# The last eight pieces of two projections by token halves, with statistic, root, residual and store for each half

### What is the reference?

```
h = x + rmsnorm(token_mixer(rmsnorm(x, ln_mix_pre)), ln_mix_post)   # mixer ends in mix @ w_out
y = h + rmsnorm(conv_ffn(rmsnorm(h, ln_ffn_pre)), ln_ffn_post)      # ffn ends in act @ w_down
# x, h, y: 256 tokens x 2048, float32; w_out 2048 x 2048, w_up 2048 x 11264, w_down 5632 x 2048
# rmsnorm(v, gain) = v / sqrt(mean(v*v over 2048) + 1e-6) * gain, a statistic of each token
```

### What does the change do?

For the last eight pieces of the last column block of the output and of the down projection, the products of token half 0 with all eight come first and then those of half 1 (`by_token_tile`); a piece counts as used when half 1 has used it. Statistic, root and residual are done for each half by itself. ScalarE runs a Sqrt on a dummy value at the fifth piece of the last block of the output projection. The unused matmuls are 8, and not 14, and the transposes of half 0 of the first column block stand ahead of them. The first piece of the up projection waits for two parts at a time, and the transposes of the second column block come behind it. On VectorE the low parts of five pieces of the up projection move behind the first residuals. The result is stored in eight DMAs of 256 KB.

```diff
...
 AHEAD = 6
+WARM = 8
 BATCHES = 2
...
             for j in range(NJ):
-                for b in range(2):
-                    sp.wait_ge(s("y_ready"), 2 * j + b + 1)
-                    sp.dma_start(out[:, j, b * 1024:(b + 1) * 1024], res[:, j, b * 1024:(b + 1) * 1024]
+                for c in range(NB):
+                    sp.wait_ge(s("y_ready"), NB * j + c + 1)
+                    sp.dma_start(out[:, j, c * 512:(c + 1) * 512], res[:, j, c * 512:(c + 1) * 512]
                                  ).then_inc(out_done, 16)
-            sp.wait_ge(out_done, 64)
+            sp.wait_ge(out_done, 16 * NJ * NB)
...
-            def out_squares(c):
-                for j in range(NJ):
+            def out_squares(c, tokens):
+                for j in tokens:
                     if j == 0:
...
+            def mixer_root(j):
+                act_e.wait_ge(s("row_inv"), j + 2)
+                nc.scalar.activation(stat[:, 0, j:j + 1], stat[:, 0, j:j + 1], ACT.Sqrt).then_inc(s("row_root"), 1)
...
                 for r in range(16):
+                    if c == NB - 1 and r == 16 - AHEAD:
+                        out_squares(c, (0,))
                     split(IN_GROUPS + c, AHEAD + r)
...
                     if c and r == 2:
-                        out_squares(c - 1)
+                        out_squares(c - 1, range(NJ))
+                    if c == NB - 1 and r == 4:
+                        nc.scalar.activation(mark[:, 3:4], ones[:, 0:1], ACT.Sqrt)
+                    if c == NB - 1 and r == 17 - AHEAD:
+                        mixer_root(0)
             split(UG, AHEAD)
-            out_squares(NB - 1)
-            act_e.wait_ge(s("row_inv"), 2)
-            nc.scalar.activation(stat[:, 0, :], stat[:, 0, :], ACT.Sqrt).then_inc(s("row_root"), 1)
+            out_squares(NB - 1, (1,))
+            mixer_root(1)
...
             hidden_hi(0)
+            slots(UG, 1, 2)
             hidden_hi(1)
-            slots(UG, 1, 3)
+            slots(UG, 2, 5)
             hidden_hi(2)
-            slots(UG, 3, 5)
+            slots(UG, 5, 8)
             hidden_hi(3)
-            slots(UG, 5, 8)
+            slots(UG, 8, 9)
             act_e.wait_ge(s("h_ready"), NJ * NB)
...
                 nc.scalar.activation(hsq[:, j, :], res[:, j, :], ACT.Square, accum_out=stat[:, 1, j:j + 1]).then_inc(s("h_sq"), 1)
-            slots(UG, 8, 13)
-            act_e.wait_ge(s("row_inv"), 3)
+            slots(UG, 9, 13)
+            act_e.wait_ge(s("row_inv"), 4)
             nc.scalar.activation(stat[:, 1, :], stat[:, 1, :], ACT.Sqrt).then_inc(s("row_root"), 1)
...
-            def down_squares(c):
-                for j in range(NJ):
+            def down_squares(c, tokens):
+                for j in tokens:
                     if j == 0:
...
             act_e.dma_start(down_gain[:, :], post_gains[1, :, :]).then_inc(s("down_gain_in"), 16)
-            act_e.wait_ge(s("row_root"), 3)
+            act_e.wait_ge(s("row_root"), 4)
             nc.scalar.activation(stat[:, 0, :], stat[:, 1, :], ACT.Sqrt)
...
                 if c and r == 0:
-                    down_squares(c - 1)
-            down_squares(NB - 1)
-            act_e.wait_ge(s("row_inv"), 4)
-            nc.scalar.activation(stat[:, 2, :], stat[:, 2, :], ACT.Sqrt).then_inc(s("row_root"), 1)
+                    down_squares(c - 1, range(NJ))
+            for j in range(NJ):
+                down_squares(NB - 1, (j,))
+                act_e.wait_ge(s("row_inv"), j + 5)
+                nc.scalar.activation(stat[:, 2, j:j + 1], stat[:, 2, j:j + 1], ACT.Sqrt).then_inc(s("row_root"), 1)
...
-            def hidden(c):
-                for j in range(NJ):
-                    residual(mixo, 0, j, c * 512, (c + 1) * 512, "h_ready")
+            def hidden(j, c):
+                residual(mixo, 0, j, c * 512, (c + 1) * 512, "h_ready")
+            def mixer_stat(j):
+                dve.wait_ge(s("m_sq"), NJ * (NB - 1) + j + 1)
+                step(V.tensor_reduce(stat[:, 0, j:j + 1], ssq[:, 0, j:j + 1, :], mybir.AxisListType.X, ALU.add))
+                inverse(stat[:, 0, j:j + 1])
+                out_tile(NB - 1, j)
...
             for c in range(NB):
-                for r in range(16):
+                for r in range(16 if c < NB - 1 else 18 - AHEAD):
+                    if c == NB - 1 and r == 16 - AHEAD:
+                        mixer_stat(0)
                     split(IN_GROUPS + c, AHEAD + r)
...
                         out_tile(c - 1, r - 2)
-            split(UG, AHEAD)
-            out_tile(NB - 1, 0)
-            dve.wait_ge(s("m_sq"), NJ * NB)
-            step(V.tensor_reduce(stat[:, 0, :], ssq[:, 0, :, :], mybir.AxisListType.X, ALU.add))
-            inverse(stat[:, 0, :])
-            out_tile(NB - 1, 1)
             dve.wait_ge(s("x_tok_in"), 16)
             dve.wait_ge(s("row_root"), 2)
+            dve.wait_ge(s("m_evac"), NJ * NB - 1)
+            for c in range(NB):
+                hidden(0, c)
+            mixer_stat(1)
+            dve.wait_ge(s("row_root"), 3)
             dve.wait_ge(s("m_evac"), NJ * NB)
-            hidden(0)
-            hidden(1)
+            hidden(1, 0)
+            hidden(1, 1)
             hidden_lo(0)
-            split(UG, AHEAD + 1)
-            split(UG, AHEAD + 2)
-            hidden(2)
+            split(UG, 2)
+            hidden(1, 2)
+            split(UG, 3)
             hidden_lo(1)
-            split(UG, AHEAD + 3)
-            split(UG, AHEAD + 4)
-            hidden(3)
+            split(UG, 4)
+            hidden(1, 3)
+            split(UG, 5)
+            split(UG, 6)
             hidden_lo(2)
-            split(UG, AHEAD + 5)
-            split(UG, AHEAD + 6)
+            for r in range(7, 12):
+                split(UG, r)
             hidden_lo(3)
+            split(UG, 12)
             for r in range(7, 12):
...
             split(UG, AHEAD + 12)
-            dve.wait_ge(s("row_root"), 3)
+            dve.wait_ge(s("row_root"), 4)
             for j in range(NJ):
...
                     down_tile(c - 1, r)
-            down_tile(NB - 1, 0)
-            dve.wait_ge(s("f_sq"), NJ * NB)
-            step(V.tensor_reduce(stat[:, 2, :], ssq[:, 1, :, :], mybir.AxisListType.X, ALU.add))
-            inverse(stat[:, 2, :])
-            down_tile(NB - 1, 1)
-            dve.wait_ge(s("row_root"), 4)
-            dve.wait_ge(s("f_evac"), NJ * NB)
             for j in range(NJ):
-                for b in range(2):
-                    residual(down, 2, j, b * 1024, (b + 1) * 1024, "y_ready")
+                dve.wait_ge(s("f_sq"), NJ * (NB - 1) + j + 1)
+                step(V.tensor_reduce(stat[:, 2, j:j + 1], ssq[:, 1, j:j + 1, :], mybir.AxisListType.X, ALU.add))
+                inverse(stat[:, 2, j:j + 1])
+                down_tile(NB - 1, j)
+                dve.wait_ge(s("row_root"), j + 5)
+                dve.wait_ge(s("f_evac"), NJ * (NB - 1) + j + 1)
+                for c in range(NB):
+                    residual(down, 2, j, c * 512, (c + 1) * 512, "y_ready")
...
-            def tile_piece(g, r, skipped):
+            def tile_piece(g, r, skipped, operand=None):
...
                 for kk in range(0, CHUNK_K, 2):
+                    if operand is not None:
+                        operand(kk)
                     high(kk)
...
+            def by_token_tile(pieces, banks):
+                for j in range(NJ):
+                    bank, t = ps[banks[j]], slice(j * P, (j + 1) * P)
+                    for i, (p, hl) in enumerate(pieces):
+                        last_ = i == len(pieces) - 1
+                        if j == 0:
+                            pe.wait_ge(lo_ready, p + 1)
+                        M(bank[:, :], hl[:, 0, t], w_hi[:, p % RING, :], start=False, stop=False, skip_group_check=True)
+                        M(bank[:, :], hl[:, 0, t], w_lo[:, p % RING, :], start=False, stop=False, skip_group_check=True)
+                        ins = M(bank[:, :], hl[:, 1, t], w_hi[:, p % RING, :], start=False, stop=last_,
+                                skip_group_check=True)
+                        if j:
+                            ins.then_inc(piece_used, 1)
+                        elif last_:
+                            ins.then_inc(s("tok_mm"), 1)
...
             for c in range(1, NB):
-                for k in range(KT):
+                for k in range(KT if c < NB - 1 else KT - RING):
                     out_piece(c, k)
+            by_token_tile([(16 * (IN_GROUPS + NB - 1) + k, mix[:, k, :, :]) for k in range(KT - RING, KT)],
+                          (2 * NB - 2, 2 * NB - 1))
...
-            def hidden_t(c):
-                pe.wait_ge(s("h_ready"), NJ * (c + 1))
+            def hidden_t(c, i, tokens):
+                for kk in range(2):
+                    for j in tokens:
+                        k = 4 * c + 2 * i + kk
+                        last = nc.tensor.transpose(ps[4 + 2 * (c % 2) + i][:, (2 * kk + j) * P:(2 * kk + j + 1) * P],
```

(43 more changed lines are left out.)

### What does the profiler show before the change?

The page is one execution under the profiler, slowest core; times in us unless marked ns, Lnnn a source line. Parts: engine busy times, 40 slices in busy tenths (PEclk is TensorE's granted clock), DMA queues, the critical chain, the costliest instruction groups (busy, mean ns, idle before and its releaser), DMA issues.

```text
span 1261.9 us, 20138 instructions
## 1 busy us (share of the span) xinstructions
PE 1226.8 (97%) x6649; PEld 1054.3 (84%) x6649; DVE 882.9 (70%) x1627; ACT 735.5 (58%) x1449; POOL 219.6 (17%) x258
## 2 busy tenths in 40 slices
PE   5999999999998999999999999999999999999996
PEld 4888889888887788788888888888888888888885
DVE  5788976784453655688878888887887885555554
ACT  6777547653677555576566566656656554544442
POOL 1122311232012000022222322322232220000000
PEclk9999999999998999999999999999999999999999
DMA  9566533652333455265555554555555565555541
GB/s 383 200 233 173 181 131 121 201 202 100 134 138 121 174 185 188 97 221 188 189 193 184 187 199 168 197 183 186 196 184 194 187 234 200 185 187 195 200 167 66
DMA packets 33173, 228.91 MB, mean 181 GB/s; under 512 B 4176, under 2 KB 4832, under 8 KB 6368
## 3 DMA queue, kind: packets, MB, share of 16 engines
q1 hardware_dynamic: 31136, 221.40, 49.4%
q10 hardware_dynamic: 1984, 6.81, 1.6%
HBM read 225.96 MB, written 2.24 MB: 181 GB/s over the span
## 4 chain that ended last, share of the span: by engine, by line
PE 93%; ACT 2%; DMA 2%; DVE 2%; issue 1%; SPq 0%; POOL 0%; DVEq 0%; ACTq 0%
PE bank L1315 37%; PE bank L1319 18%; PE bank L1339 10%; PE bank L1341 10%; PE bank L1340 10%; DMA xfeat<-in_x 1%; PE bank L1437 1%; PE bank L1413 1%; PE bank L1430 1%; PE bank L1397 1%; DVE w_lo L879 1%; PE bank L1428 1%; DMA arena<-in_post_gains 1%; PE bank L1531 0%; DVE xfeat L1155 0%
## 5 line engine op out<-in xcount | busy, mean ns | idle before, releaser
L879 DVE TENSOR_TENSOR w_lo<-raw,w_hi 128x512 fp32r<-128x512 f32 x816 | 574.6, 726 | 271.8 <-ACT w_hi L463 265.4
L463 ACT ACTIVATE w_hi<-raw 128x512 fp32r<-128x512 f32 x816 | 502.6, 631 | 360.4 <-PE bank L1341 184.0
L1315 PE MATMUL bank<-xhl,w_hi 128*128 128x512 f32 x2048 | 658.7, 399 | 12.5 <-DVE w_lo L879 11.5
L1319 PEld LDWEIGHTS bank<-xhl,w_lo 128*128 128x128 f32 x2048 | 386.3, 189 | 88.7
L1319 PE MATMUL bank<-xhl,w_lo 128*128 128x256 f32 x2048 | 403.7, 279 | 0.0
L1315 PEld LDWEIGHTS bank<-xhl,w_hi 128*128 128x128 f32 x2048 | 317.3, 189 | 14.8 <-issue 10.4
L1341 PE MATMUL bank<-w_hi,ffn_act 128*128 128x512 f32 x352 | 137.0, 389 | 0.0
L1339 PE MATMUL bank<-w_hi,ffn_act 128*128 128x512 f32 x352 | 137.0, 389 | 0.0
L1340 PE MATMUL bank<-w_lo,ffn_act 128*128 128x512 f32 x352 | 137.0, 389 | 0.0
L435 POOL TENSOR_TENSOR arena<-arena,token_scale 128x256 f32<-128x256 f32 x88 | 78.6, 907 | 302.2 <-DVE arena L884 190.0
L1238 DVE SCALAR_TENSOR_TENSOR arena<-arena,fcw 128x256 f32<-128x256 f32 x176 | 85.3, 485 | 23.9 <-DVE arena L1238 1.5
(11 more groups left out here) (222 smaller groups left out, 979.2 us busy)
## 6 DMA issues: line engine op xcount, KB each, us to landing
raw<-in_wts SPq DMA_DIRECT2D x204, 1024.0 KB, 4.7
xfeat<-in_x SPq DMA_DIRECT2D x4, 512.0 KB, 9.1
arena<-in_x_tok ACTq DMA_DIRECT2D x1, 2048.0 KB, 12.0
xfeat<-in_x_tok SPq DMA_DIRECT2D x1, 2048.0 KB, 11.1
arena<-base_rows ACTq DMA_DIRECT2D x4, 512.0 KB
out_y<-xfeat SPq DMA_DIRECT2D x4, 512.0 KB, 2.7
arena<-gate_rows SPq DMA_DIRECT2D x1, 1024.0 KB, 4.6
arena<-in_post_gains ACTq DMA_DIRECT2D x1, 1024.0 KB, 6.5
```

The lines of the kernel that those rows point to most:

```text
L463: nc.scalar.activation(w_hi[:, i % RING, :], raw[:, slot, quarter * PIECE:(quarter + 1) * PIECE], ACT.Copy).then_inc(hi_ready, 1)
L879: V.tensor_tensor(w_lo[:, i % RING, :], raw[:, slot, quarter * PIECE:(quarter + 1) * PIECE], w_hi[:, i % RING, :].bitcast(f32), ALU.subtra ...
L1315: return M(ps[j][:, :], w_hi[:, r % RING, kk * P:(kk + 1) * P], xhl[:, k, :, :].rearrange("p a t -> p (a t)"), start=(k == 0), stop=(k == ...
L1319: return M(ps[j][:, 0:T], w_lo[:, r % RING, kk * P:(kk + 1) * P], xhl[:, CHUNK_K * q + kk, 0, :], start=False, stop=False, skip_group_chec ...
```

### What were the times without the change?

| | |
|---|---|
| median of 3 runs | 1263.85 us (1263.63 to 1265.37) |
| profiled execution: its own time, its span | 1263.79 us, 1261.9 us |
| TensorE (PE) busy | 1226.8 us, 97% of the span |
| VectorE (DVE), ScalarE (ACT) busy | 882.9 us (70%), 735.5 us (58%) |
| mean granted TensorE clock | 0.994 of full speed |
| chain of work that ended last, by engine | PE 93%, ACT 2%, DMA 2%, DVE 2%, issue 1% |
| DMA | 228.91 MB, mean 181 GB/s |

### What happened to the run time?

Change in run time: -0.28%.

| | before | after |
|---|---|---|
| median of 7 runs | 1264.59 us (1262.76 to 1268.06) | 1259.98 us (1258.6 to 1261.74) |
| ratio of the times | | 0.9972, 95% interval 0.996 to 0.9984 |
| span of the profiled execution | 1261.9 us | 1258.0 us |
| start of the last output-projection matmul | 511.93 us | 512.06 us |
| start of the last down-projection matmul | 1251.45 us | 1250.41 us |

The kernel is faster by 0.16% to 0.4%. The last two lines of the table cut the span into three parts. Up to the last output-projection matmul nothing is gained (+0.13 us). From there to the last down-projection matmul 739.52 us become 738.35 us, 1.17 us less. The tail behind it falls from 10.45 us to 7.59 us, 2.86 us less. The sum is 3.9 us.

What follows compares the result with a forecast made beforehand. TensorE was taken to bound the kernel up to two boundaries, the mixer's end and the span's end. From 1263.85 us, 2.7 us (tail) and 1.1 us (mixer's end) gave 1260.05 us; predicted 1260.1 us, range 1258.6 to 1262.0.

Steps and rivals of the forecast that it cites:

- the end of the down projection: Tail behind the last matmul: a shorter residual and a smaller last store together take away 2.7 us.
- the mixer's end: Between output and up projection: 2.2 us gained, a second transpose block of 1.09 us set against it, 1.1 us remain.
- 2.40 us from the last matmul to half 1's first residual: Tail: the second half still needs what stands behind the last matmul before, 2.40 us until the first residual.
- The residual shorter by 2.1 us: Tail: VectorE has half the residual left, 4.87 us become about 2.74 us, which takes away 2.1 us.
- The last store of 256 KB: End of the span: the last store carries 256 KB instead of 512 KB, worth 0.6 us at most.
- 2.2 us in the gap: Mixer's end: earlier residual 0.4 us, one residual fewer 0.7, four fewer transposes 0.3, fewer low parts 0.8; together 2.2 us.
- 1.1 us given back: Up projection: the second block of eight transposes, 1.09 us, stands behind the first piece and no longer in the gap.
- ScalarE's first high part: Mixer's end: residual about 0.4 us earlier, first tile needing one residual not two 0.7 us, four fewer transposes 0.3 us.
- two low parts and not four: First up-projection matmul: it waits for two low parts instead of four, 0.8 us by 1.66 us for four.
- The term that was mis-sized most: Up projection: the eight transposes now behind the first piece cost 1.09 us in the stream.
- The root's table: Mixer's end: the table load (1.28 us) leaves the chain, so the residual starts about 0.4 us earlier, an estimate.
- The way to the other side: Small stores cost more than they save; late split pieces starve TensorE some 3 us beyond its gain: 1267 us; slower 0.04.

### Why was the prediction right?

The median fell from 1264.59 to 1259.98 us; 1260.1 us had been forecast, as 2.7 us from the end of the down projection and 1.1 us from the mixer's end. The profiled executions show 2.86 us and 1.17 us, and a span that is 3.9 us shorter where 3.8 us had been forecast. That the median came within 0.1 us of the forecast is partly luck: the forecast counted from 1263.85 us, the median of the kernel before was 1264.59 us in the end, and the ratio of the times, 0.9972, leaves anything from 2.0 to 5.1 us. The tail was sized well; the mixer's end came out by two errors that offset each other.

**The main cause.** Of the 3.9 us, 2.86 us come from the end of the down projection, where half the last residual and its stores left the tail. The statistic of a token needs all its columns, so before nothing of the root, the residual and the stores could start until the last matmul had ended. With the last eight pieces taken by token halves, half 0 closes 5.44 us earlier and its residual and stores run under half 1's matmuls; behind the last matmul the residual falls from 4.87 us to 2.74 us. With this change of the down projection alone the kernel took 1261.0 us against 1263.69 us, ratio 0.998 (0.997 to 0.999), and the tail, from the start of the last down-projection matmul to the span's end, was 7.56 us against 10.45 us before and 7.59 us with the whole change.

**What the prediction said of the tail.** 2.40 us from the last matmul to half 1's first residual, unchanged: measured 2.38 us. The residual shorter by 2.1 us: 2.13 us. The last store of 256 KB, 0.6 us: from the end of the last residual to the span's end 3.18 us became 2.47 us, 0.71 us, a little more than the prediction's "at most". As a step by itself the store's size is worth less, since finer steps also lengthen VectorE's work (2.74 us in place of 2.48 us for a half). With the halves kept and four stores of 512 KB the tail was 7.89 us against 7.59 us, so the size gives about 0.3 us and the halves 2.5 to 2.6 us, and with small stores but no halves the time was that of before, 1263.78 us against 1263.69 us. The Trainium skill, "DMA: Bandwidth & Descriptors", section "Anatomy of one DMA — SWDGE (gpsimd) path", fits a DMA issued from GpSimd as about 2.0 us plus bytes at 436 GB/s, an estimate of 3.2 us for 512 KB and 2.6 us for 256 KB. The stores here are issued from SyncE. Their median from issue to landing is 2.7 us for 512 KB and 2.0 us for 256 KB, 0.5 and 0.6 us below that estimate, and the step between the sizes, 0.7 us, is near the 0.6 us that it gives.

**The mixer's end.** Forecast were 2.2 us in the gap and 1.1 us given back. Measured from the last output-projection matmul, the first up-projection matmul came after 5.57 us in place of 7.47 us, 1.90 us. The parts: the first residual of the second half 0.33 us earlier (0.4 forecast), ScalarE's first high part 1.21 us earlier in all (1.4 forecast), and 0.69 us from there to the matmul (2.58 us became 1.89 us), which waits for two low parts and not four (0.8 forecast). Each term was somewhat too large. The parts are read from the two traces; no run separates them. The smaller number of unused matmuls belongs to this gain too, by an estimate: fourteen took 3.33 us before, and from 512.65, where they start now, they would last until 515.98, past the 515.26 at which the transposes of half 1 start.

**The term that was mis-sized most.** The prediction priced the eight transposes that now stand behind the first piece at 1.09 us, the length of their row. Put back into the gap they gave 0.88 us: the middle part, from the last output-projection to the last down-projection matmul, fell from 738.35 us to 737.47 us. A row of eight overlapping transposes lasts longer than what it takes from the stream. So what is given back was priced 0.2 us too high and the gain in the gap 0.3 us too high, and the two errors offset each other: that 1.1 us came out near the measured value is in part luck. At the transposes behind the fourth piece of the up projection 1.04 us were left. The other 0.13 us of the 1.17 us arise at the two matmuls behind the sixteenth piece, which take 0.66 us of the stream in place of 0.80 us; the reason is open.

**The root's table.** The prediction gave about 0.4 us to the load's leaving the old chain, and against that chain 0.33 us were measured. In the changed kernel the early load is worth more, and in another way: with the Sqrt on a dummy value left out, the load falls ahead of half 0's root, still under half 1's matmuls, and the first up-projection matmul came 0.55 us later (6.12 us in place of 5.57 us). ScalarE has five high parts to write there in order, and the load of 1.28 us pushes them and half 1's squares back by 0.57 us. The Trainium skill, "ScalarE: Activation LUTs", section "What ACT_TABLE_LOAD costs", gives about 1283 ns for the load, as here. It adds a drain of about 1380 ns for each switch. In this run the instruction ahead ends at 508.79, the load runs from 508.81 to 510.09 and the root starts at 510.10, so no drain is seen; the measured 1.28 us decide.

**The way to the other side** was that small stores cost more to issue than they save and that VectorE, with five low parts put behind the residuals, starves TensorE, to 1267 us in all; its 3 us for the starving came from no row. Neither came. With small stores and no halves the tail was 10.27 us against 10.45 us. And even with the transposes back in the gap, and so an earlier demand for pieces, the transposes behind the fourth piece came earlier by the full 0.88 us.

### What carries over to other kernels?

Where a row statistic closes a product, let the last pieces in the ring run for one part of the rows and then for the other: the order cost no matmul time here (739.53 us against 739.52 us between the two projections' last matmuls with the down projection reordered alone), and the work on the first part's finished bank is hidden. At the end of a kernel this pays in full, while in the middle it pays only as far as the work moved out of the gap doesn't come back into the stream; what can still run in the remaining gap should stay there. A table load off the chain may still cost when an in-order engine has its queue full behind it.

### What was not expected of the hardware?

A residual of 512 columns takes 0.685 us (2.74 for four) and one of 1024 columns 1.24 us (2.48 for two), so halving the step costs about 0.13 us for each 1024 columns, about 0.5 us for the whole residual, most of the 0.7 us that the smaller last store saves when there are no halves. TensorE stood idle for 1.71 us ahead of the first up-projection matmul, with eight unused matmuls and not fourteen before it, and the granted clock stayed at full speed, 2.4 GHz (start and end of a stretch, its length, busy time of each engine, granted clock as a share of full speed, DMA share, GB/s; changed kernel):

```profile
512.00:520.00 8.00, 5.75 (x35) 4.50 (x34) 6.62 (x15) 3.65 (x10) 0.00 (x0) 1.00 0.00 1
520.00:530.00 10.00, 10.00 (x65) 8.87 (x64) 8.57 (x18) 6.37 (x15) 0.00 (x0) 1.00 0.37 121
```

How many of the unused matmuls are needed for that was not tried.
